# Two-layer backbone on eight cores: channel tiles in one block ahead of the prompt's attention, latent attention in pairs of units

## The chip, the cores and the metric

The kernel runs on the eight cores of one Trainium2 chip. Every core executes the same program on its own slice of the batch and all of the weights; the cores don't exchange anything. The metric is the device time of the slowest core in microseconds (us).

## What is computed

Two groups of tokens pass two layers of width 1024. A core has four prompt sequences of 256 tokens (h = 0, "the prompt") and one grid of 1024 latent tokens (h = 1, "the latents"), so 1024 tokens of each. Every sub-layer is modulated by a condition vector and ends in a residual and a layer norm.

```python
# layer 0
proj = modulate(x, shift, scale) @ w_in_a          # 512 Fourier channels, 8 q heads, 2 k, 2 v
f = fft2(f, over tokens and 64 channels).real
q, k = rms_norm(q), rms_norm(k)                    # latents: axial rope, cached keys and values
attn = softmax(q k^T / 8) v                        # prompt: 256 keys, latents: 1024 + 512
x = LN(alpha * x + gate * (concat(f, attn) @ w_out_a))
# layer 1: the same with a gated convolution in place of Fourier and attention
# both layers end in
x = LN(alpha * x + gate * ((silu(g) * a) @ w_down))   # a, g = conv3(modulate(x) @ w_up)
```

The kernel returns both groups' tokens and the prompt's keys and values.

## The kernel before

Activations lie with channels on the partitions: eight chunks of 128 channels by 1024 tokens. Each engine has its own instruction list, written by hand and in program order: `tensor_program`, `scalar_program`, `vector_program`, `gpsimd_program` and `sync_program`. Nothing reorders them. A step waits with `wait_ge` for named events of other engines. TensorE writes to eight banks of PSUM; `claim` makes it wait until the last readers of a bank are done with it. Weights come in five slots over GpSimd's DMA queue, each load in the order of `load_order()` as soon as its slot is free.

The order of the stages is: opening (modulation, the prompt's Fourier projection); `qkv_pass`, sixteen passes g of one token tile each (eight of the prompt, then eight of the latents); `attention_prompt`; `attention_sample`; from then on (335 us) the large products: `ffn_up`, `project`, `mixer_conv`.

In `qkv_pass` TensorE makes the queries, keys and values of a tile, ScalarE copies and squares them, VectorE and GpSimd normalise and rotate them (`heads`, `rotate`), TensorE turns them (`transposes`), VectorE moves the turned ones (`move_transposed`). Beside this run the Fourier transform over the tokens (`dft_prompt`, `dft_sample`), that over the channels (`dft_channels`), and the latents' Fourier projection (`f_tile(1, n, 7)`, eight tiles, all in bank 7), two tiles in each of passes 4 to 7 by `F1_AT`.

`attention_prompt` has sixteen units: scores of two key tiles, one exponential of 128 by 1024 on ScalarE (`exponential`), values, division by the sums on VectorE (`normalise`), two transposes (`turn_back`) and the copy to its place (`put_back`). The scores of unit u + 2 are issued ahead of the values of unit u, in two pairs of banks (0, 1 and 2, 3). Between the units stand by `FILL_AT` the last two transposes of the latents, their eight channel tiles (bank 6) and two slices of the modulation. The copy of a channel's first half out of PSUM is ScalarE's, that of its second half VectorE's.

`attention_sample` has 96 units: eight jobs (four pairs of heads by two blocks of 512 queries) of twelve key tiles. A unit is two score matmuls of 64 rows (they run side by side), one exponential and eight value matmuls. Units 1 to 56 also hold two (at units 12, 24, 36 and 48: six) matmuls of the prompt's output projection (`output_part`), whose results VectorE takes up in `output_half`, `output_square` and `output_sum`. Then follow the statistics (`stats_half`, `variance_half`, `root_first`) and the norm's eight chunks (`normalise_first`), in units counted from `OUT_END` = 56. At the end of a job come `normalise`, `turn_back`, `put_back`; values of jobs 0 to 5 and 7 are summed in banks 4 and 5, those of job 6 in 6 and 7. TensorE's `turn_back` of the last job stands ahead of `ffn_up`. Slices of the second layer's modulation are spread over the units by `ADA1_AT`.

`project` multiplies by an output matrix in eight tiles d. The sums of the block before (`mean_owed`, `squares_owed`) are issued after a tile. The very last projection is split in blocks of 512, 256 and 256 tokens. A norm of one projection is a generator; `step(norm)` in later loops does the next piece of it, as in `mixer_conv`.

Names of the profile: `psall` is PSUM, `x` and `h` are the tokens before and after modulation, but `x` also holds latents' queries and keys, exponentials and the prompt's transform; `actr` holds the prompt's queries and keys and later the inner activations; `convr` scratch, heads and sums; `slot` weights. L404 is TensorE's `mm`, L862 ScalarE's `activate`, L1120, L1123, L1126 and L1129 are VectorE's `tt`, `stt`, `ts` and `cp`.

## Time and profile before

| | before |
|---|---|
| median of 3 runs | 1670.93 us (1527.47 to 1789.79) |
| profiled execution, own time | 1525.2 us |
| its span, slowest core | 1523.6 us |
| spans of all cores | 1518.8 to 1523.6 us |
| busy share of the span: TensorE, VectorE, ScalarE, GpSimd | 94%, 69%, 43%, 32% |
| mean granted clock of TensorE, by core | 0.974 to 0.978 |
| chain that ended last, by engine | TensorE 85%, VectorE 6%, DMA 4%, ScalarE 3% |

The span runs from the first to the last instruction of the slowest core; the profiled execution's own time has 1.6 us more around it. A row of the timeline gives start and length in us, engine (PE is TensorE, DVE VectorE, ACT ScalarE, POOL GpSimd), line, operation, output and inputs, the shapes, the number of like instructions merged in it, and in brackets how long the engine was idle before and who released it. The granted clock is a share of 2.4 GHz; 0.5 is 1.2 GHz.

### The profile page before, as it was taken

Reading aid. Unit: us, or ns where it says so; the run is one execution under the profiler, and the core shown is the slowest. Engines: PE = TensorE matmul, PEld = TensorE weight load, DVE = VectorE, ACT = ScalarE, POOL = GpSimd, SP = SyncE. Lnnn points to the kernel's source line nnn. Section 1 sums busy time; section 2 is a strip of 40 time slices with the busy share of each in tenths; the row PEclk is TensorE's granted clock in tenths of the full one; section 3 lists DMA queues with packets and bytes.
Section 4 is the critical chain, followed back from the end, with each engine's and each line's share of the span. In section 5 each row is a group of like instructions: output and inputs, shape, how many; then the busy total and the mean of one; then the engine's idle time right before and its main releaser. Section 6 shows DMA issues by size and latency. Waiting matters only on the chain.

```text
span 1523.6 us, 22245 instructions; the slowest of 8 cores (1518.8 to 1523.6 us)
## 1 busy us (share of the span) xinstructions
PE 1425.9 (94%) x8322; PEld 683.5 (45%) x8322; DVE 1057.3 (69%) x1127; ACT 655.4 (43%) x730; POOL 487.2 (32%) x385
## 2 busy tenths in 40 slices
PE   1789789889999999999999999999999999999996
PEld 0345444444444444444444444444444444444465
DVE  0267744588777697999524977977998525999557
ACT  0344578774444333555312423424555313444324
POOL 1135403203444432444331004005344332354322
PEclk9999889889999999999999999999999999999998
DMA  9967637976444533444544335334444533579202
GB/s 192 241 141 114 100 57 127 145 147 125 83 71 83 100 66 56 82 71 77 103 78 73 71 63 98 62 57 77 75 79 79 96 66 65 109 136 187 45 29 83
DMA packets 39769, 145.03 MB, mean 95 GB/s; under 512 B 5360, under 2 KB 9968, under 8 KB 39408
## 3 DMA queue, kind: packets, MB, share of 16 engines
q0 software_dynamic: 29584, 122.57, 47.2%
q1 hardware_dynamic: 10080, 21.05, 4.6%
q8 instruction: 68, 1.11, 0.3%
q14 instruction: 37, 0.30, 0.1%
HBM read 252.52 MB, written 9.44 MB: 172 GB/s over the span
## 4 chain that ended last, share of the span: by engine, by line
PE 85%; DVE 6%; DMA 4%; ACT 3%; issue 2%; POOL 0%; DVEq 0%; ACTq 0%; POOLq 0%
PE psall L404 84%; DMA slot<-w_ada 3%; DVE convr L1120 2%; DVE x L1120 1%; ACT convr L862 1%; DMA slot<-w_qkv 1%; ACT x L862 1%; DVE convr L1243 0%; DVE h L1126 0%; DVE x L1123 0%; DVE h L1129 0%; PE psall L711 0%; ACT rstd L862 0%; DVE x L1129 0%; ACT actr L862 0%
## 5 line engine op out<-in xcount | busy, mean ns | idle before, releaser
L404 PE MATMUL psall<-h,slot 128*128 128x512 bf16 x3840 | 843.5, 380 | 0.4 <-issue 0.4
L404 PEld LDWEIGHTS psall<-h,slot 128*128 128x128 bf16 x3840 | 372.0, 98 | 441.7 <-issue 3.8
L1123 DVE SCALAR_TENSOR_TENSOR convr<-psall,vec,convr 128x1023 f32<-128x1023 f32 (+1 forms) x352 | 447.2, 1280 | 70.0 <-ACT convr L862 51.1
L862 ACT ACTIVATE convr<-psall,vec 128x1024 f32<-128x1024 f32 x176 | 196.0, 1114 | 295.4 <-POOL actr L1675 152.3
L404 PE MATMUL psall<-actr,slot 128*128 128x512 bf16 (+1 forms) x1378 | 294.5, 376 | 2.4 <-DVE x L1123 2.4
L1123 DVE SCALAR_TENSOR_TENSOR x<-psall,dv,x 128x1024 f32<-128x1024 f32 (+2 forms) x88 | 86.9, 991 | 207.9 <-PE psall L404 207.8
L1675 POOL TENSOR_TENSOR actr<-convr 128x1024 bf16<-128x1024 f32 x88 | 208.4, 2368 | 26.5 <-ACT convr L862 23.0
L404 PEld LDWEIGHTS psall<-actr,slot 128*128 128x128 bf16 x1378 | 134.7, 98 | 160.8 <-issue 3.4
L862 ACT ACTIVATE convr<-x 128x1024 f32<-128x1024 f32 (+2 forms) x72 | 62.2, 866 | 265.2 <-DVE x L1123 256.7
L1657 POOL DMA_DIRECT2D slot<-w_up x88 | 51.3, 583 | 384.2 <-PE psall L404 373.9
L1120 DVE TENSOR_TENSOR x<-x,rstd 128x1024 f32<-128x1024 f32 (+2 forms) x160 | 168.0, 1068 | 3.0 <-ACT rstd L862 0.5
L1733 POOL TENSOR_TENSOR convr<-convr 128x1024 f32<-128x1024 f32 (+2 forms) x60 | 125.1, 2085 | 115.3 <-ACT convr L862 101.9
L862 ACT ACTIVATE x<-psall,negb 128x1024 bf16<-128x1024 f32 x112 | 120.7, 1116 | 21.7 <-PE psall L404 21.3
L862 ACT ACTIVATE convr<-convr 128x1024 f32<-128x1024 f32 (+1 forms) x120 | 99.3, 827 | 16.9 <-DVE convr L1123 15.2
L404 PE MATMUL psall<-slot,h 128*128 128x512 bf16 (+1 forms) x384 | 80.3, 366 | 15.3 <-DMA slot<-w_f 7.2
L404 PE MATMUL psall<-x 128*128 128x65 bf16 (+1 forms) x960 | 77.1, 248 | 9.4 <-ACT x L862 8.9
L862 ACT ACTIVATE convr<-psall 128x640 f32<-128x640 f32 (+2 forms) x56 | 39.2, 731 | 93.0 <-PE psall L404 77.4
L1120 DVE TENSOR_TENSOR convr<-convr,x 128x1024 f32<-128x1024 f32 (+5 forms) x60 | 62.9, 1048 | 6.6 <-DVE x L1123 2.0
L404 PEld LDWEIGHTS psall<-x 128*128 128x128 bf16 (+1 forms) x960 | 40.6, 101 | 59.6 <-issue 58.0
L862 ACT ACTIVATE h<-x,dv 128x1024 bf16<-128x1024 f32 x40 | 49.3, 1232 | 38.7 <-DVE x L1120 38.7
L404 PEld LDWEIGHTS psall<-slot,h 128*128 128x128 bf16 x384 | 37.7, 101 | 50.9 <-issue 25.6
L404 PE MATMUL psall<-actr,x 128*128 128x256 bf16 (+2 forms) x458 | 56.1, 281 | 0.1
(84 smaller groups left out, 749.2 us busy)
## 6 DMA issues: line engine op xcount, KB each, us to landing
slot<-w_up POOLq DMA_DIRECT2D x88, 512.0 KB, 5.6
slot<-w_ada POOLq DMA_DIRECT2D x32, 768.0 KB, 10.6
slot<-w_down POOLq DMA_DIRECT2D x25, 704.0 KB, 7.2
slot<-w_conv POOLq DMA_DIRECT2D x16, 768.0 KB, 7.5
x<-xT SPq DMA_DIRECT2D x16, 512.0 KB, 13.8
slot<-w_out POOLq DMA_DIRECT2D x16, 512.0 KB, 5.6
yT<-x SPq DMA_DIRECT2D x8, 512.0 KB, 5.7
x<-w_down POOLq DMA_DIRECT2D x5, 704.0 KB, 14.4
```

Source lines behind the costliest of these rows:

```text
L404: return pe.e.matmul(*a, **k)
L862: return act.e.activation(out=out, in_=in_, func=func, scale=scale, bias=bias)
L1120: return dve.e.tensor_tensor(out=out, in0=in0, in1=in1, op=op)
L1123: return dve.e.scalar_tensor_tensor(out=out, in0=in0, scalar=scalar, in1=in1, op0=op0, op1=op1)
L1657: pool.e.dma_start(out=slots[SLOT_OF[name]][:, 0:n], in_=src).then_inc(*C.inc("slot%d_in" % SLOT_OF[name], "w", *name))
L1675: return pool.e.tensor_tensor(out=out, in0=in0, in1=in1, op=ALU.mult)
L1733: pool.e.tensor_tensor(out=sacc[:, 0:n], in0=zsq[0][:, 0:n] if d == 1 else sacc[:, 0:n], in1=zsq[d % 2][:, 0:n], op=ALU.add).then_inc(*C.i ...
```

## The change

- The latents' eight Fourier tiles are spread one, two, two, three over passes 4 to 7 instead of two each, the first of a pass now behind its transposes in pass 4.
- The eight channel tiles of the latents leave the space between the prompt's units and stand ahead of its first scores (`tiles_end`), in banks 0 to 3, with the transposes of tile 6 in their middle. ScalarE copies six of the eight halves, VectorE the second halves of channels 0 and 2. The last two modulation slices (`last_slices`) and the transposes of tile 7 stand after the first two scores. The prompt's values use four banks in turn instead of three (`4 + u % 4` in place of `prompt_bank(u)`, on all engines).
- `attention_sample` on TensorE goes in pairs: scores of units u + 2 and u + 3, values of u and u + 1, then what else the two units hold. Two modulation slices move from units 22 and 46 to 20 and 44. The second half of the statistics comes one unit later, the root and the eight chunks of the norm three units later. VectorE's division at the end of a job stands ahead of that unit's output work.
- In `project` with blocks of 256 tokens the owed sums are issued after tile 1 instead of tile 0. In `mixer_conv` ScalarE and VectorE do four steps of the norm in a chunk instead of three.

```diff
@@ -98,7 +98,7 @@
...
 SCALE_IN = (2, 3, 3, 3, 4, 4, 4, 5)
-F1_AT = {4: (0, 1), 5: (2, 3), 6: (4, 5), 7: (6, 7)}
+F1_AT = {4: ((), (0,)), 5: ((1,), (2,)), 6: ((3,), (4,)), 7: ((5,), (6, 7))}
@@ -159,10 +159,8 @@
...
 ADA_AT.update({10 + i: 8 + i for i in range(6)})
-FILL_AT = {0: ("tr", 6), 2: ("ch", 0, 0), 3: ("ch", 0, 1), 5: ("ch", 1, 0), 6: ("ch", 1, 1), 8: ("ch", 2, 0),
-           9: ("ch", 2, 1), 11: ("ch", 3, 0), 12: ("ch", 3, 1), 14: ("tr", 7), 15: ("mod",)}
 UNITS = 96
-ADA1_AT = {6: 0, 14: 1, 22: 2, 30: 3, 38: 4, 46: 5, 52: 6, 56: 7, 60: 8, 62: 9, 64: 10, 68: 11, 72: 12, 74: 13, 78: 14,
+ADA1_AT = {6: 0, 14: 1, 20: 2, 30: 3, 38: 4, 44: 5, 52: 6, 56: 7, 60: 8, 62: 9, 64: 10, 68: 11, 72: 12, 74: 13, 78: 14,
@@ -330,12 +328,6 @@
...
-    def tr_bank(h, i):
-        return 6 if h == 1 and i >= 6 else 4 + i % 2
...
-    def prompt_bank(jb):
-        return (4, 5, 7)[jb % 3]
@@ -444,7 +436,7 @@
...
         def transposes(h, i):
-            b = tr_bank(h, i)
+            b = 4 + i % 2
@@ -521,7 +513,7 @@
...
                 qkv_tile(h, i, ADA_AT.get(g))
-                for n in F1_AT.get(g, ())[0:1]:
+                for n in F1_AT.get(g, ((), ()))[0]:
@@ -530,7 +522,7 @@
...
                     transposes((g - 2) // 8, (g - 2) % 8)
-                for n in F1_AT.get(g, ())[1:]:
+                for n in F1_AT.get(g, ((), ()))[1]:
@@ -615,8 +607,9 @@
...
                     ins.then_inc(*C.inc("pe_done", "pr", l, h, which, b, d))
-                    mean_owed()
-                    squares_owed()
+                    if n > 256 or d > 0:
+                        mean_owed()
+                        squares_owed()
@@ -680,7 +673,7 @@
...
                         keys = pT[u % 4][:, a * 512 + n * nq + t * 128:a * 512 + n * nq + (t + 1) * 128]
-                        ins = mm(bank(prompt_bank(u))[:, 65 * (2 * a + t):65 * (2 * a + t) + 65], keys,
+                        ins = mm(bank(4 + u % 4)[:, 65 * (2 * a + t):65 * (2 * a + t) + 65], keys,
@@ -706,33 +699,38 @@
...
             nt = jobs_of(h)[jb][2] // 128
-            ot = bank(prompt_bank(jb) if h == 0 else value_bank(jb)).bitcast(BF16)
+            ot = bank(4 + jb % 4 if h == 0 else value_bank(jb)).bitcast(BF16)
...
-        def fill(kind, *which):
-            if kind == "tr":
-                transposes(1, *which)
-            elif kind == "ch":
-                dft_channels(1, *which, 6)
-            else:
-                claim([6], ("modlast",))
-                for s in (14, 15):
-                    ada_mms(0, s, bank(6)[:, 6 * s - 84:6 * s - 78], s == 14)
+        def tiles_end():
...
+            for c in range(4):
+                dft_channels(1, c, 0, 2 * (c % 2))
+                dft_channels(1, c, 1, 2 * (c % 2) + 1)
+                if c == 1:
+                    transposes(1, 6)
...
+        def last_slices():
...
+            claim([6], ("modlast",))
+            for s in (14, 15):
+                ada_mms(0, s, bank(6)[:, 6 * s - 84:6 * s - 78], s == 14)
...
         def attention_prompt():
+            tiles_end()
...
             scores(0, 1, 1)
+            last_slices()
+            transposes(1, 7)
             for u in range(16):
-                claim([prompt_bank(u)], ("attn", 0, u))
+                claim([4 + u % 4], ("attn", 0, u))
...
                     turn_back(0, u - 1)
-                if u in FILL_AT:
-                    fill(*FILL_AT[u])
@@ -768,31 +766,31 @@
...
             scores(1, 1, 1)
-            for u in range(UNITS):
-                if u + 2 < UNITS and (u == 1 or u % 12 != 1):
-                    scores(1, u + 2, u % 2)
-                g0, g1, g2 = OUT_SPAN[u]
+            for u in range(0, UNITS, 2):
+                if u + 2 < UNITS:
+                    scores(1, u + 2, 0)
+                    scores(1, u + 3, 1)
...
                     jb = u // 12
+                    g0, g1, g2 = OUT_SPAN[u]
...
                     output_part(g1, g2)
-                    if jb > 0:
-                        scores(1, u + 3, (u + 1) % 2)
...
                     raw = 0
-                    values_sample(u)
-                else:
-                    values_sample(u)
-                    output_part(g0, g2)
-                if u in ADA1_AT:
-                    ada_mms(1, ADA1_AT[u], bank(value_bank(u // 12))[:, 300 + 6 * raw:306 + 6 * raw], False)
-                    raw += 1
-                if u >= 72 and u % 12 == 3:
+                values_sample(u)
+                values_sample(u + 1)
+                if u >= 72 and u % 12 == 2:
                     turn_back(1, u // 12 - 1)
-                if u in (OUT_END + 5, OUT_END + 8):
-                    stats_half(0 if u == OUT_END + 5 else 1)
+                for v in (u, u + 1):
+                    if v % 12 != 0:
+                        output_part(OUT_SPAN[v][0], OUT_SPAN[v][2])
+                    if v in ADA1_AT:
+                        ada_mms(1, ADA1_AT[v], bank(value_bank(v // 12))[:, 300 + 6 * raw:306 + 6 * raw], False)
+                        raw += 1
+                    if v in (OUT_END + 5, OUT_END + 9):
+                        stats_half(0 if v == OUT_END + 5 else 1)
@@ -927,14 +925,14 @@
...
                 if h == 0:
-                    for n in F1_AT.get(g, ())[0:1]:
+                    for n in F1_AT.get(g, ((), ()))[0]:
...
                         *C.inc("act_done", "Gb", 0, i))
-                    for n in F1_AT.get(g, ())[1:]:
+                    for n in F1_AT.get(g, ((), ()))[1]:
@@ -944,17 +942,20 @@
...
-            for u in range(17):
-                if u < 16:
-                    exponential(0, u)
-                kind, *which = FILL_AT.get(u - 1, (None,))
-                if kind == "ch" and which[1] == 0:
-                    c = which[0]
-                    act.wait_ge("bd", 1, c, 0)
-                    activate(hh[1][:, c, 0:512], bank(6), AF.Copy).then_inc(*C.inc("act_done", "fo", 1, c, 0))
-                if kind == "mod":
-                    act.wait_ge("ada", 0, 15)
-                    activate(mod[:, 0, 84:96], bank(6)[:, 0:12], AF.Copy).then_inc(*C.inc("act_done", "modlast"))
+            for c in range(4):
+                b = 2 * (c % 2)
+                act.wait_ge("bd", 1, c, 0)
+                activate(hh[1][:, c, 0:512], bank(b), AF.Copy).then_inc(*C.inc("act_done", "fo", 1, c, 0))
+                if c % 2 == 1:
+                    act.wait_ge("bd", 1, c, 1)
+                    activate(hh[1][:, c, 512:513], bank(b + 1)[:, 0:1], AF.Copy)
+                    activate(hh[1][:, c, 513:1024], bank(b + 1)[:, 511:0:-1], AF.Copy).then_inc(
+                        *C.inc("act_done", "fo", 1, c, 1))
+            exponential(0, 0)
+            act.wait_ge("ada", 0, 15)
+            activate(mod[:, 0, 84:96], bank(6)[:, 0:12], AF.Copy).then_inc(*C.inc("act_done", "modlast"))
+            for u in range(1, 16):
+                exponential(0, u)
@@ -1041,7 +1042,7 @@
...
                 exponential(1, u)
-                if u == OUT_END + 10:
+                if u == OUT_END + 13:
@@ -1054,7 +1055,7 @@
...
                 activate(y, u, AF.Identity, scale=vslice("convc", 8 + c, 1)).then_inc(*C.inc("act_done", "cmid", h, c))
-                for _ in range(3):
+                for _ in range(4):
@@ -1230,7 +1231,7 @@
...
         def move_transposed(h, i):
-            ptr = bank(tr_bank(h, i)).bitcast(BF16)[:, 0:768].rearrange("p (m n) -> p m n", n=128)
+            ptr = bank(4 + i % 2).bitcast(BF16)[:, 0:768].rearrange("p (m n) -> p m n", n=128)
@@ -1315,13 +1316,20 @@
...
             heads(15)
+            move_transposed(1, 6)
+            for c in (0, 2):
+                dve.wait_ge("bd", 1, c, 1)
+                b = bank(2 * (c % 2) + 1)
+                cp(hh[1][:, c, 512:513], b[:, 0:1])
+                cp(hh[1][:, c, 513:1024], b[:, 511:0:-1]).then_inc(*C.inc("dve_done", "fo", 1, c, 1))
+            move_transposed(1, 7)
...
                 dve.wait_ge("o", 0, jb)
-                o4 = bank(prompt_bank(jb))[:, 0:260].rearrange("p (a t n) -> p a t n", a=2, n=65)
+                o4 = bank(4 + jb % 4)[:, 0:260].rearrange("p (a t n) -> p a t n", a=2, n=65)
@@ -1343,7 +1351,7 @@
...
             j, q0, nq, _ = jobs_of(h)[jb]
-            b = prompt_bank(jb) if h == 0 else value_bank(jb)
+            b = 4 + jb % 4 if h == 0 else value_bank(jb)
@@ -1463,14 +1471,6 @@
...
                     put_back(0, jb - 1)
-                kind, *which = FILL_AT.get(jb - 1, (None,))
-                if kind == "tr":
-                    move_transposed(1, *which)
-                if kind == "ch" and which[1] == 1:
-                    c = which[0]
-                    dve.wait_ge("bd", 1, c, 1)
-                    cp(hh[1][:, c, 512:513], bank(6)[:, 0:1])
-                    cp(hh[1][:, c, 513:1024], bank(6)[:, 511:0:-1]).then_inc(*C.inc("dve_done", "fo", 1, c, 1))
@@ -1546,6 +1546,8 @@
...
                     put_back(1, u // 12 - 1)
+                if u % 12 == 11:
+                    normalise(1, u // 12)
@@ -1556,13 +1558,11 @@
...
                     total_sums(0, 0, "mix", 0, 0, T)
-                if u in (OUT_END + 6, OUT_END + 9):
+                if u in (OUT_END + 6, OUT_END + 10):
                     variance_half(0 if u == OUT_END + 6 else 1)
-                at = u - OUT_END - 11
+                at = u - OUT_END - 14
...
                     normalise_first(at // 3)
-                if u % 12 == 11:
-                    normalise(1, u // 12)
@@ -1584,7 +1584,7 @@
...
                 tt(actT[:, c, :], pair(wc_pair(c, 2)), y, ALU.mult).then_inc(*C.inc("dve_done", "cact", h, c))
-                for _ in range(2 if c > 0 else 3):
+                for _ in range(3):
```

## Rows read from the trace of the kernel before

**Rows 1.** the page, first line.

```profile
span 1523.6 us, 22245 instructions; the slowest of 8 cores (1518.8 to 1523.6 us)
```

**Rows 2.** windows: length; busy (count) PE, PEld, DVE, ACT, POOL; PEclk, DMA share, GB/s.

```profile
168.00:180.00 12.00, 6.51 (x62) 3.55 (x63) 8.49 (x18) 5.53 (x9) 4.61 (x6) 0.52 0.87 133
200.00:212.00 12.00, 9.49 (x121) 4.57 (x119) 3.04 (x19) 6.83 (x8) 1.12 (x2) 0.61 0.50 76
314.00:322.00 8.00, 6.04 (x101) 3.65 (x99) 7.31 (x7) 8.00 (x9) 0.53 (x1) 1.00 1.03 172
335.00:1524.00 1189.00, 1171.55 (x5586) 547.12 (x5584) 883.55 (x809) 471.58 (x464) 397.40 (x285) 0.99 0.46 83
```

**Rows 3.** timeline: start, length, what (idle before); passes 4 to 6.

```profile
90.37 2.29 PE L404 MATMUL psall<-slot,h 128*128 128x512 bf16 x5 [3.17 <-DVE h L1126]
...
109.08 3.18 PE L404 MATMUL psall<-slot,h 128*128 128x512 bf16 x14 [0.37 <-ACT actr L862]
```

**Rows 4.** timeline, from the last passes into the prompt's attention.

```profile
168.59 3.11 ACT L862 ACTIVATE x<-psall,negb 128x1024 bf16<-128x1024 f32 x3
...
173.05 1.53 POOL L1701 TENSOR_TENSOR convr<-convr 128x640 f32<-128x640 f32 x1 [1.97 <-DVE convr L1120]
...
174.75 1.03 DVE L1120 TENSOR_TENSOR convr<-convr 128x512 bf16<-128x512 f32 x2 [1.85 <-ACT x L862]
...
177.23 0.61 DVE L1129 COPY x<-psall 128x512 bf16<-128x512 bf16 x2
...
178.02 1.06 PE L404 MATMUL psall<-actr,cbfs 128*128 128x511 bf16 x3
...
183.25 0.74 DVE L1129 CAST h<-psall 128x1 bf16<-128x1 f32 x2
...
185.33 3.12 ACT L862 ACTIVATE x<-psall,negb 128x1024 bf16<-128x1024 f32 x3
```

**Rows 5.** timeline, end of the prompt's attention, start of the latents'.

```profile
199.18 0.79 PE L454 MATMUL psall<-cbfs,convr 128*128 128x128 bf16 x6 [0.59 <-DVE convr L1335]
...
202.20 1.42 PE L404 MATMUL psall<-scT,slot 128*128 128x2 bf16 x48 [1.58 <-DVE x L1129]
...
204.49 2.12 ACT L862 ACTIVATE x<-psall,negb 128x1024 bf16<-128x1024 f32 x2 [0.60 <-PE psall L404]
```

**Rows 6.** timeline, latents' attention with output matmuls, boundary after unit 23.

```profile
239.68 0.38 PE L711 MATMUL psall<-cbfs,convr 128*128 128x128 bf16 x4 [1.59 <-DVE convr L1120]
...
239.90 0.81 PE L404 MATMUL psall<-h,slot 128*128 128x512 bf16 x3
...
240.65 0.98 PE L404 MATMUL psall<-x 64*128 64x512 bf16 x18
...
241.46 0.60 PE L404 MATMUL psall<-h,slot 128*128 128x512 bf16 x2
...
241.99 0.74 PE L404 MATMUL psall<-x 64*128 64x512 bf16 x10
...
242.48 4.42 ACT L862 ACTIVATE x<-psall,negb 128x1024 bf16<-128x1024 f32 x4 [0.23 <-PE psall L404]
```

**Rows 7.** timeline, second half of the latents' attention.

```profile
298.41 1.15 ACT L862 ACTIVATE rstd<-rstd,epsln 128x1024 f32<-128x1024 f32 x1 [3.32 <-DVE rstd L1123]
...
300.88 1.23 DVE L1120 TENSOR_TENSOR rstd<-rstd 128x1024 f32<-128x1024 f32 x1 [2.56 <-ACT rstd L862]
...
333.67 0.17 DVE L1129 COPY mod<-psall 128x6 f32<-128x6 f32 x1 [1.24 <-PE psall L404]
```

**Rows 8.** timeline, last projection.

```profile
1470.08 2.56 PE L404 MATMUL psall<-actr,h 128*128 128x256 bf16 x22
...
1492.07 0.60 PE L404 MATMUL psall<-convr,cbfs 128*128 128x256 bf16 x2 [2.61 <-DVE convr L1120]
...
1492.51 4.23 PE L404 MATMUL psall<-actr,h 128*128 128x256 bf16 x22
...
1511.26 0.48 DVE L1123 SCALAR_TENSOR_TENSOR x<-psall,dv,x 128x256 f32<-128x256 f32 x1 [1.39 <-PE psall L404]
```

## The prediction

> **What bounds the kernel now.** I read the page's first line, then the stages as windows, then the chain of waits to see which engine carries each stage, and then the timeline where the diff's lines run. The execution's span is 1523.6 us on the slowest core [rows 1] and its own time 1525.2. From 335 us on TensorE is busy in 1171.55 of 1189 us at full clock [rows 2]: nothing that leaves TensorE's instructions alone can win there, except at the very end. All parts of the change but two act before 335 us. There no engine is full all the time; TensorE, ScalarE and VectorE hand work to each other, and where TensorE waits long its clock is granted at half (0.52 of full in 168 to 180, 0.61 in 200 to 212) [rows 2]. So I follow the waits, part by part, in the clock of this execution. The three times shown are 1527.47, 1670.93 (their median) and 1789.79; the profiled execution stands 0.1% under the lowest and 8.7% under the median. My sum and my predicted time are for an execution like the profiled one. Set against the median, the same shift would read 1664.6; but the three lie 262 us apart, which nothing in the change moves.
>
> **Part 1, the latents' Fourier tiles (F1_AT).** In pass 4 TensorE stands 3.17 us before the first of them, since VectorE is still modulating the latents [rows 3]. The new order puts the pass's prompt transform and the six transposes there (about 0.9 us of work by my estimate; six transposes alone take 0.79 at half clock [rows 5]) and drops that pass's wait of 0.37 us for the bank [rows 3]. Against this, pass 7 now has two tiles directly after each other in bank 7: the second waits for ScalarE's copy, about 0.9 us (bounds: the 0.37 seen with work between, and 1.3, work and wait together). Net -0.4 to -0.9; I take **-0.6**. Bounds 0 and -1.3: later passes are bound by the ScalarE-VectorE chain, which moves forward with the tiles or not at all.
>
> **Part 2, the prompt's attention.** Before: the first exponential starts at 168.59, and the latents' first at 204.49 [rows 4, 5]. Three exponentials take 3.12 us, one each 1.00 [rows 4], so sixteen need 16.1; the rest is fills and waits. After: eight channel tiles and transposes of tile 6 go first. ScalarE's copies are no obstacle, VectorE's are. The copy of the second half of channel 0 is written behind the last heads, which wait for GpSimd's rotation: it ends at 174.58, the two heads' products at 175.78 [rows 4]. Then the move of tile 6 (0.61) and the copy (0.74) [rows 4]: 177.15. Only now may TensorE write bank 1 again; three tiles stand before it, at half clock, 1.0 each (1.06 seen) [rows 4], then scores (0.6, plus 0.1 to start): the first exponential at **180.95**, 12.4 later than before. Behind TensorE's first two scores stand 48 modulation matmuls (1.42) and six transposes (0.79) [rows 5], then the third scores 0.6: the third exponential at 184.6. Thirteen more starts at 1.00 and 1.11 for the last give 198.7. Nothing stands between the units now: three units took 5.0 us with two fills among them, against 3.1 of exponentials. At the end remain the values, the division, two transposes and the first scores: 2.1 us, instead of 6.0 with the transposes and slices among them. The latents' first exponential comes at 200.8: **-3.7**. Four banks instead of three cost and bring nothing, since the put-back had long been done where ScalarE set the pace. Bounds: -6 (clock full throughout, no late copy), +2 (VectorE's copies and GpSimd's rotation another 5 us late).
>
> **Part 3, clock and weights at the start of the latents' part.** 200 to 212 runs at 0.61 of full clock, with 9.49 us of matmul busy [rows 2]. Without the stop of 1.58 and the slack around it [rows 5] the clock should stay up; and the slots of the last two modulation slices come free 20 us earlier. I take **-1.0**, bounds 0 and -2.
>
> **Part 4, units in pairs while the output projection runs (units 1 to 56).** Before, a unit takes 1.10 us (four exponentials in 4.42, of which the last counts 1.11): 0.53 for two output matmuls (241.46 to 241.99), 0.57 left for scores and eight values. Three outputs take 0.75 (239.90 to 240.65), so one is 0.22 and the change from full rows to 64 rows costs 0.09. Scores and sixteen values take 0.81 (240.65 to 241.46), so eight values are 0.24 and the scores 0.33, with 0.1 of change in them again [rows 6]. A pair saves one change each way: TensorE's work falls from 2.20 to **2.00 us a pair**. But the second scores of a pair need the second exponential of the pair before. Follow one loop: pair k-1's exponentials start at s; both are done at s + 1.00 + 1.11; some 0.15 later, the lag I take for a waiting matmul, the second scores start; then 0.33 + 0.48 of values + 0.97 of four outputs with the change, and 0.49 from scores to exponential (241.99 to 242.48) [rows 6]: 4.53 for two pairs, 2.27 a pair, a trifle over 2.20. So the saving turns into a wait of 0.27 on TensorE. Some 24 pairs stand in this loop: about +1.6. At the four unit-12 boundaries six outputs and the turn give TensorE more than the loop, so 0.2 each is kept: -0.8. Sum **+0.8**. Bounds: -5.6 (28 pairs at 2.00, no loop) and +3 (each modulation slice lengthens the loop in full). The division moved ahead of VectorE's output work costs nothing: at the second boundary it came late (1.59 of wait [rows 6]), but now the same output work stands between it and the put-back, for which the next values wait.
>
> For a pair's wait of 0.27 the row to go by is 314 to 322, where TensorE waits once a unit and is busy in 6.04 of 8 us: clock 1.00 [rows 2]. So no clock is lost in the sum. The Trainium skill (TensorE: Matmul & The Clock Gate, "A second HAM failure mode: psum-queue depth-cycling") says the opposite may happen: frequent micro-idles between groups that cycle through PSUM banks make the clock swing between its levels. It is the third rival.
>
> **Part 5, the latents' second half.** Before, ScalarE stops 3.32 us ahead of the norm's logarithm, because it asks for the variance after unit 66; asked after 69, it computes instead [rows 7]. Yet the end isn't ScalarE's. From 300.88 VectorE works through eight normalised chunks of some 3.4 us, two divisions and two put-backs almost without rest until 1.24 us before 333.67 [rows 7]. The second statistics come one unit later and both pairs' values stand before them, while total_sums now stands behind the division and ahead of the put-back: the variance, and with it this chain, starts about 1.4 later. The 1.24 of rest absorbs it: **+0.1**. TensorE will wait some 2 us for the turn of job 6, hidden under the same chain. Bounds -1.5 and +2.
>
> **Part 6, the last projection.** With 256 columns, sums owed from the block before now follow the second tile. Before, TensorE stood 2.61 us there and then ran 22 matmuls at half clock, 4.23 instead of 2.56 [rows 8]: 4.3 at stake. But the first block's sums come a tile (2.4) later too, and VectorE, behind which TensorE's wait stood, ends its own total some 2 us later. What is left is mostly the rest VectorE had before its last product (1.39 [rows 8]) and a little of the same kind before the one ahead of it: **-1.9**, bounds 0 and -4.3. Four norm steps a chunk instead of three in the conv mixers fall under TensorE [rows 2], as do the moved modulation slices (the same number, in other units): 0, at worst +2 if VectorE runs late.
>
> **Sum:** -0.6 - 3.7 - 1.0 + 0.8 + 0.1 - 1.9 = -6.3; 1525.2 - 6.3 = **1518.9**.
>
> **Rivals.** (1) *The pairs' loop doesn't bind*, since the waiting matmuls start sooner than I take; part 4 becomes -5.6: 1512.5. For it: each term of the loop is small and 2.27 is near 2.20. Against: the exponential's 1.11 is firm. (2) *The block in front of the prompt's attention gives nothing*: VectorE's copies or the clock cost another 3.7 us: 1522.6; if part 6 gives nothing either, 1524.5. For it: everything in the block hangs on one late rotation. It holds also the case that the change isn't what it says: the transposes of tile 6 split the block and wait for VectorE's heads, so it is not one block. (3) *Slower: the clock falls in the pairs.* Place: the output stretch, 205 to 280. At half clock a pair's 2.00 becomes 3.3 to 3.5 (by 4.23 to 2.56), 1.2 more than 2.27. Six such pairs eat the whole forecast; with half of the 28 it is +17 and 1536; all 28 would give 1552. For it: regular idle of 12% and half clock around 205 already [rows 2]. Against: 314 to 322.
>
> **Chances.** Forecast 0.45, rival 1 0.18, rival 2 0.27, rival 3 0.10. The predicted time is the forecast's. The range takes in rivals 1 and 2 and part of the bounds: 1509 to 1529; above lies rival 3, below only all bounds at once. About 2% (1494.7 and 1555.7) is what a measurement of this kernel can tell from no change. Faster than that needs 30 us, more than all bounds together give: 0.01. Slower needs 30, rival 3 in nearly every pair plus another loss: 0.03. Within: 0.96.
>
> **What would show it.** Right: first prompt exponential near 180, the latents' first near 200; a steady pair of 2.25 to 2.3 us with 0.27 of TensorE's idle in it, released by ScalarE; ScalarE without the 3.32 stop but VectorE without rest before ffn_up, which starts at 330 to 331; no 2.61 stop in the last projection, and the last product some 2 us nearer the end of its matmuls. Wrong: pairs at 2.0 to 2.1; half clock inside 215 to 280; a third exponential after 188; TensorE idle in the conv mixers.

## The result

The changed kernel takes 1537.48 us in the median of 4 runs (1536.10 to 1538.39). Against the executions of the kernel before at 1527.5 the ratio is **1.0068, 95% interval 1.0050 to 1.0085**; in this document a median is of all executions of a kernel and a ratio with its interval of the undisturbed ones alone, so before's median beside it, 1599.24, with two disturbed ones in it (1670.93 and 1789.79), is not used. The forecast was 1518.9 with a range up to 1529: the time lies above the range, and the change, forecast 6 us faster, costs 10.

The first line of the page of after answers to [rows 1], and the windows below to [rows 2] (the same columns):

```profile
span 1534.6 us, 22242 instructions; the slowest of 8 cores (1526.5 to 1534.6 us)
```

```profile
168.00:180.00 12.00, 5.45 (x32) 2.29 (x33) 6.49 (x11) 3.40 (x8) 3.33 (x4) 0.57 0.81 132
200.00:212.00 12.00, 10.61 (x118) 5.19 (x118) 1.60 (x10) 9.74 (x10) 0.00 (x0) 0.73 0.00 1
215.00:280.00 65.00, 58.16 (x774) 30.05 (x776) 30.57 (x43) 49.84 (x48) 23.87 (x16) 1.00 0.69 119
335.00:1534.00 1199.00, 1171.12 (x5576) 545.35 (x5574) 881.69 (x791) 471.52 (x464) 399.55 (x285) 0.99 0.45 81
```

TensorE's busy time behind 335 us is what it was (1171.12 against 1171.55), but the stretch is 10 us longer. So the loss is mostly idle time of TensorE in the large products, exactly where nothing was expected. Here is the front on after's slowest core, which answers to [rows 4, 5 and 7]: first exponential of the prompt, of the latents, and TensorE's last turn with the first product of `ffn_up` behind it.

```profile
179.26 1.12 ACT L860 ACTIVATE x<-psall,negb 128x1024 bf16<-128x1024 f32 x1
...
199.36 2.12 ACT L860 ACTIVATE x<-psall,negb 128x1024 bf16<-128x1024 f32 x2 [2.21 <-PE psall L396]
...
331.61 0.58 PE L704 MATMUL psall<-cbfs,convr 128*128 128x128 bf16 x4 [3.55 <-DVE convr L1121]
331.99 2.34 PE L396 MATMUL psall<-h,slot 128*128 128x512 bf16 x5
```

Before, `ffn_up` began at 335.1 on the core shown, now at 332.0. One core is a poor witness: the cores of one execution differ at this start by 3.0 us before (332.3 to 335.4) and by 6.5 us after (325.9 to 332.4), and in their spans by 5 and 8. So I took the starts of the same instructions on all eight cores of each profiled execution and averaged them (us; "mixer" is the time from VectorE's first to its last gated product in each of the two conv mixers, seven chunks):

| mean over 8 cores | latents' first exponential | ffn_up starts | mixer, prompt | mixer, latents | last gated product to the end | span |
|---|---|---|---|---|---|---|
| before | 202.4 | 333.9 | 72.5 | 72.5 | 501.7 | 1521.1 |
| after | 199.7 | 330.2 | 79.9 | 80.0 | 499.9 | 1531.6 |

After is 3.7 us ahead when the large products start, loses **7.4 us in each mixer**, and wins 1.8 in the last projection; 1.1 more are lost between `ffn_up`'s start and the first gated product: +10.5 of span altogether.

These 1.1 go with the clock. In after `ffn_up` begins at half clock on all eight cores; before, it did so on three of eight. From its start to the first gated product the three took 500.8 to 501.5 us, the other five 499.5 to 499.8. Here are the first 4 us of it in after (slowest core) and before (core 1, one of the five), with the columns of [rows 2]:

```profile
332.00:336.00 4.00, 4.00 (x12) 1.50 (x11) 3.38 (x23) 0.00 (x0) 0.00 (x0) 0.50 1.03 352
334.80:338.80 4.00, 4.00 (x22) 1.80 (x19) 3.46 (x23) 0.33 (x1) 0.00 (x0) 1.00 0.95 296
```

What happens in a mixer chunk is plain in the timeline of after, VectorE and then ScalarE and TensorE over the same microseconds:

```profile
860.12 1.23 DVE L1121 TENSOR_TENSOR actr<-psall,convr 128x1024 bf16<-128x1024 f32 x1 [0.17 <-DVE convr L1124]
...
862.39 0.81 DVE L1127 TENSOR_SCALAR x<-x,vec 128x1024 f32<-128x1024 f32 x1
863.11 2.55 DVE L1121 TENSOR_TENSOR x<-x,rstd 128x1024 f32<-128x1024 f32 x2
865.58 0.81 DVE L1127 TENSOR_SCALAR x<-x,vec 128x1024 f32<-128x1024 f32 x1
868.01 1.23 DVE L1121 TENSOR_TENSOR convr<-psall,convr 128x1024 f32<-128x1024 f32 x1 [1.62 <-ACT convr L860]
...
873.41 1.23 DVE L1121 TENSOR_TENSOR actr<-psall,convr 128x1024 bf16<-128x1024 f32 x1 [0.17 <-DVE convr L1124]
```

```profile
862.57 1.24 ACT L860 ACTIVATE h<-x,dv 128x1024 bf16<-128x1024 f32 x1 [5.39 <-DVE x L1121]
865.75 1.24 ACT L860 ACTIVATE h<-x,dv 128x1024 bf16<-128x1024 f32 x1 [1.95 <-DVE x L1121]
866.90 1.00 ACT L860 ACTIVATE convr<-psall 128x1024 f32<-128x1024 f32 x1
...
869.38 11.88 PE L396 MATMUL psall<-h,slot 128*128 128x512 bf16 x48 [2.78 <-DVE convr L1121]
```

The fourth step of ScalarE in a chunk is a write of h. It waits for the norm's sum that VectorE ends just before 865.7, takes 1.24 us, and only behind it comes ScalarE's copy of the convolution's result for the next chunk, 1.00 us. VectorE's first product of the next chunk needs that copy: VectorE rests 1.62 us. The chunk lasts 13.3 us (VectorE's gated product, the rows that write `actr`, starts at 860.12 and at 873.41) where TensorE needs 10.36 (72.5 / 7). TensorE has some slack and then stands: on this core 1.21, 2.78 and 1.42 us in the prompt's mixer, 0.88, 2.79 and 2.79 in the latents'. TensorE idles for VectorE, VectorE for ScalarE, and ScalarE for VectorE.

### The profile page after: what moved, and what is told of

It reads as the page before. It is cut to its first block, busy times and chain, and to the rows that moved or that the text cites. A ratio compares the mean times of both kernels' runs of the same rounds, so it can differ in the third digit from the quotient of the medians.

```text
span 1534.6 us, 22242 instructions; the slowest of 8 cores (1526.5 to 1534.6 us)
## 1 busy us (share of the span) xinstructions
PE 1421.8 (93%) x8322; PEld 683.2 (45%) x8322; DVE 1056.3 (69%) x1123; ACT 651.9 (42%) x734; POOL 490.5 (32%) x385
## 4 chain that ended last, share of the span: by engine, by line
PE 76%; DVE 12%; ACT 4%; DMA 4%; issue 4%; POOL 0%; DVEq 0%; ACTq 0%; POOLq 0%
PE psall L396 75%; DMA slot<-w_ada 4%; DVE x L1121 4%; DVE convr L1121 3%; ACT convr L860 2%; DVE convr L1124 1%; ACT x L860 1%; DVE actr L1121 1%; DVE x L1124 1%; DVE h L1127 0%; DVE convr L1244 0%; ACT rstd L860 0%; DVE x L1127 0%; PE psall L704 0%; DVE rstd L1121 0%
## 5 line engine op out<-in xcount | busy, mean ns | idle before, releaser
L1124 DVE SCALAR_TENSOR_TENSOR x<-psall,dv,x 128x1024 f32<-128x1024 f32 (+2 forms) x88 | 86.9, 990 | 201.0 <-PE psall L396 200.8
L860 ACT ACTIVATE x<-psall,negb 128x1024 bf16<-128x1024 f32 x112 | 116.3, 1117 | 28.9 <-PE psall L396 28.5
L396 PE MATMUL psall<-slot,h 128*128 128x512 bf16 (+1 forms) x384 | 79.7, 364 | 12.3 <-DMA slot<-w_f 6.4
L396 PE MATMUL psall<-x 128*128 128x65 bf16 (+1 forms) x960 | 69.1, 247 | 17.9 <-ACT x L860 14.1
```

Of the source, the lines that this page charges most:

```text
L396: return pe.e.matmul(*a, **k)
L860: return act.e.activation(out=out, in_=in_, func=func, scale=scale, bias=bias)
L1124: return dve.e.scalar_tensor_tensor(out=out, in0=in0, scalar=scalar, in1=in1, op0=op0, op1=op1)
```

## The experiments

The comparisons are with the kernel before on the same chip; its median there was 1526.5 us (e1 to e4), 1526.8 (e5 to e8) and 1527.6 (e9, e10).

### e1: the changed kernel with the norm steps of before

```diff
 # mixer_conv, ScalarE
-                for _ in range(4):
+                for _ in range(3):
 # mixer_conv, VectorE
-                for _ in range(3):
+                for _ in range(2 if c > 0 else 3):
```

> The changed kernel with the conv mixers' norm steps as before (three a chunk on ScalarE; on VectorE one inside a chunk and two behind it). Theory A (the fourth step costs the time: VectorE's sum in a chunk rises above TensorE's, and ScalarE's last h stands ahead of its copy): the two mixers lose 2 x 8.4 us of the changed trace, so 1537.5 - 16.8 = 1520.7, and the rest of the change is a gain of 6 to 7 against before. Theory B (the steps cost at most 2 as predicted, and the mixers are slower for another reason, such as weights or work shifted by the earlier stages): 1535 to 1538, with the waits in the mixers still there.

1523.13 us, ratio 0.9972 (0.9962 to 0.9982). The mixers take 72.5 and 72.2 us again, the mean span is 1517.7. Undoing this one part turns the loss into a gain: the norm steps cost 14 to 15 us (14.4 by the medians, 14.7 by the ratios), and the rest of the change wins 3.4 (4.3 by the ratio). Theory A holds; its size was 2.4 us too large, since a mixer loses 7.4 on the mean of the cores and not 8.4.

### e2: the kernel before with four norm steps

The same two lines the other way round, in the kernel before.

> The kernel before with four norm steps a chunk in the conv mixers and nothing else changed. Theory A: 1527.5 + 16.8 = 1544, slower by 1.1%, with a period of 13.3 us in the first chunks of a mixer instead of 10.36. Theory B: 1527.5 to 1529.5.

1539.19 us, ratio 1.0082 (1.0066 to 1.0098), +12.7; mixers 79.8 and 80.0. The part does it alone, whatever comes in front. The size expected was too large by 4 us. The same rest is there, before VectorE's first product and behind the same two writes of ScalarE:

```profile
869.10 1.24 ACT L862 ACTIVATE h<-x,dv 128x1024 bf16<-128x1024 f32 x1 [1.95 <-DVE x L1120]
870.25 1.00 ACT L862 ACTIVATE convr<-psall 128x1024 f32<-128x1024 f32 x1
...
871.35 1.22 DVE L1120 TENSOR_TENSOR convr<-psall,convr 128x1024 f32<-128x1024 f32 x1 [1.62 <-ACT convr L862]
```

Two readings remained. VectorE has more norm work in a chunk and is simply too slow for TensorE's 10.36; or its work would do, and the rest is what breaks it.

### e3: a step of ScalarE behind its copy (a miss)

```diff
 # mixer_conv, ScalarE, changed kernel: behind the copy y <- pair
+                if c > 0:
+                    step(norm)
 ...
-                for _ in range(4):
+                for _ in range(3 if c > 0 else 4):
```

> The changed kernel, four steps a chunk, but ScalarE's fourth step stands behind its copy of the next chunk out of PSUM instead of ahead of it. VectorE's instructions are the same. If the hand-off makes part of the loss (VectorE's last sum, ScalarE's h, ScalarE's copy, VectorE's product in one row; 1.62 us of VectorE's idle a chunk), the period falls from 13.3 to about 11.7 us, the loss in a mixer from 8.4 to about 4, and the time to 1528 to 1529. If VectorE's own sum alone makes it, 1537 as the changed kernel.

1536.52 us, ratio 1.0063 (1.0045 to 1.0081): nothing gained. Taken at face value this speaks against the hand-off. But ScalarE's generator has two steps for each h, and one of them is empty. The row shows that I moved the empty one, since h still stands ahead of the copy:

```profile
868.03 1.24 ACT L860 ACTIVATE h<-x,dv 128x1024 bf16<-128x1024 f32 x1 [1.95 <-DVE x L1123]
869.18 1.00 ACT L860 ACTIVATE convr<-psall 128x1024 f32<-128x1024 f32 x1
```

So e3 tested nothing. Changing the steps of one engine alone (four on ScalarE and three on VectorE, or the reverse) wasn't tried: as I read the code, the two lists would wait for each other for good.

### e5: the h really behind the copy

```diff
 # against e3
-                for _ in range(3 if c > 0 else 4):
+                for _ in range(3):
```

> The changed kernel, with ScalarE's order in the conv mixers shifted by one step from the second chunk on: the write of h that stood ahead of its copy of the convolution's result now stands behind it (in the run e3 the step that went behind the copy was the empty one of each pair, as its trace shows, so e3 did not test this). Theory A, hand-off: VectorE's rest of 1.62 us ahead of u in each long chunk comes from that h (1.24 us) and the copy (1.00 us) in a row behind VectorE's own sum; with it gone a long chunk lasts VectorE's own 11.7 us instead of 13.3, and the four or so long chunks of each of two mixers give back 6 to 10 us: 1527 to 1530.5. Theory B, VectorE's work alone sets the period and the rest only moves elsewhere: 1536 to 1537, period of 13.3 us kept.

1523.09 us, ratio 0.9971 (0.9957 to 0.9985), the same as e1, though VectorE still does four steps a chunk. Theory A holds and was too cautious: I had left 1.2 us a chunk for VectorE's extra work, and it costs nothing. VectorE, then ScalarE:

```profile
861.82 2.55 DVE L1123 TENSOR_TENSOR x<-x,rstd 128x1024 f32<-128x1024 f32 x2
864.28 0.81 DVE L1129 TENSOR_SCALAR x<-x,vec 128x1024 f32<-128x1024 f32 x1
865.00 1.22 DVE L1123 TENSOR_TENSOR convr<-psall,convr 128x1024 f32<-128x1024 f32 x1
```

```profile
861.27 1.24 ACT L860 ACTIVATE h<-x,dv 128x1024 bf16<-128x1024 f32 x1 [5.39 <-DVE x L1123]
862.42 1.00 ACT L860 ACTIVATE convr<-psall 128x1024 f32<-128x1024 f32 x1
864.46 1.24 ACT L860 ACTIVATE h<-x,dv 128x1024 bf16<-128x1024 f32 x1 [1.04 <-DVE x L1123]
```

The copy ends 1.6 us before VectorE asks for it, and VectorE goes from its norm straight into its product. A long chunk lasts VectorE's own 11.58 us (gated products at 858.82, 870.41 and 881.99). That is still slower than TensorE's 10.36, yet TensorE never waits in the mixer, and both mixers take 72.5. The reason is in the whole, not in the chunk. The norm has a fixed number of steps; four a chunk only puts them earlier, and the chunks behind them are short (the product at 892.1 is followed by one at 899.0). With e5's start shifted onto e1's (836.9 to 836.1), VectorE is at most 3.4 us late against e1 (892.1 less 0.8 against 887.9), and TensorE can run at least that far ahead. In the changed kernel the rests come on top: with its start shifted likewise (833.9 to 836.1) VectorE is 5.1 us late at its third product and 8.5 at its fourth, and the slack is gone.

### e4: the owed sums alone

```diff
 # project, in the kernel before, blocks of 256
-                    mean_owed()
-                    squares_owed()
+                    if n > 256 or d > 0:
+                        mean_owed()
+                        squares_owed()
```

> The kernel before with the owed sums of 256-token blocks behind the second tile, alone. As predicted in part 6: -1.9 us, 1525.6. Rivals: the whole 4.3 us of stop and half clock comes back (1523), or nothing, as VectorE's delay eats it (1527.5). The comparison of times can hardly tell 2 us; the trace's last projection (from its first matmul to the end) decides.

1524.84 us, ratio 0.9986 (0.9976 to 0.9996), -1.7 to the median of before beside it and -2.1 by the ratio; the last projection is 1.5 us shorter on the mean of the cores (500.1 against 501.7 in the tables). In place of the stop of 2.61 us [rows 8] three short ones stand, 2.3 us together, and what was saved is the half clock: behind them 11 matmuls take 1.36 us, where 22 took 4.23 before:

```profile
1485.54 2.56 PE L404 MATMUL psall<-actr,h 128*128 128x256 bf16 x22 [0.61 <-DVE x L1124]
1488.81 2.56 PE L404 MATMUL psall<-actr,h 128*128 128x256 bf16 x22 [0.70 <-DVE x L1124]
1492.36 0.60 PE L404 MATMUL psall<-convr,cbfs 128*128 128x256 bf16 x2 [0.99 <-DVE convr L1121]
1492.81 1.36 PE L404 MATMUL psall<-actr,x 128*128 128x256 bf16 x11
```

### e6 and e7: the pairs taken out, and put in alone

e6 is e1 with `attention_sample` of before (unit by unit, slices at 22 and 46, root at +10); e7 is the kernel before with the pairs, their slices and their root. The core of e6:

```diff
-            for u in range(0, UNITS, 2):
-                if u + 2 < UNITS:
-                    scores(1, u + 2, 0)
-                    scores(1, u + 3, 1)
+            for u in range(UNITS):
+                if u + 2 < UNITS and (u == 1 or u % 12 != 1):
+                    scores(1, u + 2, u % 2)
```

> The changed kernel with three norm steps in the mixers, and the latents' attention unit by unit as before (with its two modulation slices and its root where they stood). What is left of the change is the block of the channel transforms, F1 spread and the owed sums. Against 1523.1 us with pairs (e1). Theory A, pairs cost: by landmarks of the two traces the stretch from the latents' first exponential to the ffn's start grew from 130.6 to 132.6 us with pairs, 2.4 us of it the wait for a modulation slice; so without pairs 1520.5 to 1521.5. Theory B, pairs are neutral or gain, the lead of the block being lost elsewhere: 1523 or more.

> The kernel before with the pairs alone (and their slices and root), nothing else of the change. Against 1526.5 us of the kernel before. Theory A: pairs cost +2.0 us, so 1528 to 1529. Theory B, neutral or a gain: 1526.5 or less. The prediction's Parts 4 and 5 had +0.9 for it.

e6: 1521.79 us, ratio 0.9967 (0.9956 to 0.9978). e7: 1526.25 us, ratio 1.0002 (0.9992 to 1.0012). The two don't agree with one theory: taking the pairs out gains 1.3 (0.8 by the ratios, whose intervals overlap), putting them in costs nothing that can be measured. My +2.0, read from one core of each trace, was wrong; the means over eight cores give 131.5 us from the latents' first exponential to `ffn_up` for before, 130.6 for e7, 131.3 for e6 and 132.0 for e1. Such a mean is itself uncertain by about 1 us: e4, whose kernel is before's up to the last projection, has its latents' first exponential at 201.4 where before has 202.4. And `ffn_up`'s start is too early a mark. In all seven traces with pairs (after, e1, e3, e5, e7, e8, e9) it begins at half clock on all eight cores, in the five without (before, e2, e4, e6, e10) on two to five of eight; from there to the first gated product the pairs take 501.2 to 501.5 us, the single units 500.1 to 500.8. So the pairs lose about 0.9 us behind that mark, a cost that the prediction put at nothing. The pairs as changed are neutral within about 1 us.

### e8: modulation slice 2 at unit 26

In after TensorE has one long stop in the output stretch, for the transfer of a modulation slice that was moved from unit 22 to unit 20. The row of the timeline, and the waits of TensorE in the window 205 to 280 (engine, tile and line, releaser: us in total, times, longest), where it is the only DMA:

```profile
231.29 0.74 PE L396 MATMUL psall<-scT,slot 128*128 128x2 bf16 x24 [2.40 <-DMA slot<-w_ada]
```

```profile
PE psall L396 <- ACT x L860: 3.8, 10, 0.4
PE psall L396 <- DMA slot<-w_ada: 2.4, 1, 2.4
PE psall L396 <- DVE h L1130: 1.3, 1, 1.3
```

```diff
-ADA1_AT = {6: 0, 14: 1, 20: 2, 30: 3, ...
+ADA1_AT = {6: 0, 14: 1, 26: 2, 30: 3, ...
```

> The kernel of e1 (pairs, block, three norm steps) with modulation slice 2 at unit 26 instead of unit 20. Theory A, the 2.40 us for which TensorE waits at 231.3 us for the transfer of that slice, and 1.28 us at the boundary behind it, are real delay: 1520 to 1521. Theory B, they are hidden, since the exponentials of ScalarE set the end of the stretch or the wait comes back at another slice: 1523, as e1.

1520.75 us, ratio 0.9958 (0.9945 to 0.9971), 2.4 under e1 (2.1 by the ratios), and 130.3 us for the latents' part instead of 132.0. Theory A. The intervals of e1 and e8 overlap, and e8's mean span is only 0.5 us shorter; but the same edit on top of e5 (e9, below) gives 3.2 us by the medians, 2.4 by the ratios and 1.7 of mean span. So the gain is shown by two comparisons together, its size roughly. In after the transfer is issued at 222.3, right behind the matmuls of the slice before, and takes 8.9 us; six units later it has landed. The first values behind the boundary then wait 1.81 us instead of 1.28, so part comes back there:

```profile
239.34 0.64 PE L396 MATMUL psall<-x 128*128 128x65 bf16 x16 [1.81 <-DVE h L1130]
```

### e9 and e10: the whole change mended, and the block alone

e9 is the changed kernel with both edits, e5's order and e8's slice. e10 is the kernel before with the block of channel tiles and `F1_AT` only; it is e6 with the sums of before.

> The whole change (block, pairs, four norm steps, owed sums) with two lines mended: ScalarE's write of h behind its copy (as e5) and modulation slice 2 at unit 26 (as e8). Theory A, both losses are independent of each other and there is no third: e5's 1523.1 less the 2.4 us of e8 against e1, so 1520 to 1521.5. Theory B, VectorE's 11.6 us chunks still cost something that e5's comparison with e1 was too coarse to show: 1522 or more.

> The kernel before with the block of the channel transforms and F1 spread over the prompt's groups, nothing else: latents unit by unit, three norm steps, owed sums as before. Against 1526.8 us of before. The prediction's Parts 1 and 2 gave it -4.3 us; the difference of e6 and e4 (4.98 less 2.1) gives -2.9: theory A, the block alone gains 2.5 to 4.3, so 1522.5 to 1524.3; theory B (the prediction's rival that the block gives nothing, the rest of e6's gain being chance): 1526 or more.

e9: **1519.93 us** (1519.40 to 1522.45), ratio **0.9955 (0.9942 to 0.9969)**: faster than both kernels, and 1 us from the forecast.

```profile
span 1519.0 us, 22104 instructions; the slowest of 8 cores (1513.5 to 1519.0 us)
```

e10: 1524.07 us, ratio 0.9994 with a wide interval (0.9966 to 1.0021), since one execution took 1538.70 where six took 1522.88 to 1524.42; by itself it decides nothing. Its trace shows the gain, 2.8 us at the latents' first exponential and 3.3 at `ffn_up`. Over all traces that exponential comes at 201.4 to 202.6 us without the block (four traces) and at 199.2 to 200.6 with it (eight), 2.4 us apart on average:

| mean over 8 cores | latents' first exponential | ffn_up starts | mixer, prompt | mixer, latents | last gated product to the end | span |
|---|---|---|---|---|---|---|
| e1 (three steps) | 199.2 | 331.2 | 72.5 | 72.2 | 499.8 | 1517.7 |
| e2 (before, four steps) | 202.2 | 334.6 | 79.8 | 80.0 | 500.4 | 1535.8 |
| e3 (empty step moved) | 199.8 | 331.2 | 80.3 | 79.4 | 499.8 | 1532.2 |
| e4 (before, late sums) | 201.4 | 332.9 | 72.5 | 72.5 | 500.1 | 1518.7 |
| e5 (h behind the copy) | 199.9 | 331.3 | 72.5 | 72.5 | 499.8 | 1517.7 |
| e6 (e1, single units) | 199.6 | 330.9 | 72.5 | 72.2 | 500.2 | 1516.7 |
| e7 (before, pairs) | 202.6 | 333.2 | 72.5 | 72.2 | 501.8 | 1521.7 |
| e8 (e1, slice at 26) | 200.6 | 330.9 | 72.5 | 72.2 | 499.8 | 1517.2 |
| e9 (both edits) | 199.6 | 329.3 | 72.5 | 72.5 | 500.1 | 1516.0 |
| e10 (before, block) | 199.6 | 330.6 | 72.5 | 72.2 | 501.7 | 1517.6 |

## Why the prediction was wrong, point by point

**The step that failed** is the last sentence of Part 6: "Four norm steps a chunk instead of three in the conv mixers fall under TensorE [rows 2] ...: 0, at worst +2 if VectorE runs late." It cost 14.4 us (e1 against after), and 12.7 put alone into the kernel before (e2). The sentence argued from a share: 1171.55 of 1189 us busy. That says what TensorE does, not how far it can run ahead of its consumer. The work did fall under TensorE, as e5 shows; what didn't is the order of the two lists, in which ScalarE's h, behind VectorE's own last sum, came ahead of the copy for which VectorE waited next. The prediction's own method for the pairs, to follow one loop through every engine and wait, was not used on the chunk. It would have given 1.24 + 1.00 us of ScalarE behind VectorE's sum, against the 0.81 that VectorE has left to do.

**The same sentence, second half:** "as do the moved modulation slices (the same number, in other units)" at 0. One cost 2 to 3 us (e8 against e1, e9 against e5). The number of matmuls is the same, but a slice is also a transfer, and its slot comes free at a time that didn't move with it.

**Part 1** (-0.6). The order changed as described: the stop of 3.17 us [rows 3] before the first tile is 0.16 now. But 2.66 us of waiting for VectorE's copy of the prompt's keys (the cast into `convr`) stand ahead of the pass's transposes, two matmul groups in front of it, which the prediction didn't name:

```profile
88.75 0.49 PE L446 MATMUL psall<-cbfs,convr 128*128 128x128 bf16 x6 [2.66 <-DVE convr L1130]
89.09 1.67 PE L396 MATMUL psall<-slot,h 128*128 128x512 bf16 x7
90.92 0.38 PE L396 MATMUL psall<-slot,h 128*128 128x512 bf16 x1 [0.16 <-DVE h L1127]
```

What the part is worth alone was not measured.

**Part 2** (-3.7). The bank that VectorE's copy gives back late is there, as said, but comes free at 175.84 instead of 177.15:

```profile
175.84 2.77 PE L396 MATMUL psall<-actr,cbfs 128*128 128x511 bf16 x9 [3.35 <-DVE h L1130]
```

The first exponentials come at 179.26 and 199.36, forecast 180.95 (the terms given for it add up to 180.85) and 200.8. On the mean of the cores the gain of Parts 1 and 2 is 2.7 to 2.8 us (after and e10) instead of 4.3: right in kind, a third too large. One likely reason is that it was set against the 204.49 of the slowest core [rows 5], where the eight average 202.4; that isn't shown.

**Part 3** (-1.0). The granted clock in 200 to 212 rose from 0.61 [rows 2] to 0.73, less than "should stay up". Its value wasn't isolated.

**Part 4** (+0.8). The best part. Four exponentials and the gap to the next pair take 4.54 us (257.53 to 262.07); 4.53 was forecast. TensorE waits for ScalarE in every second pair only, but for 0.38. The clock in 215 to 280 is 1.00, so rival 3 fell. The +0.8 by itself was not measured.

```profile
257.53 4.14 ACT L860 ACTIVATE x<-psall,negb 128x1024 bf16<-128x1024 f32 x4 [0.47 <-PE psall L396]
...
259.80 0.98 PE L396 MATMUL psall<-x 64*128 64x512 bf16 x18 [0.38 <-ACT x L860]
...
262.07 2.12 ACT L860 ACTIVATE x<-psall,negb 128x1024 bf16<-128x1024 f32 x2 [0.40 <-PE psall L396]
```

The Trainium skill (TensorE: Matmul & The Clock Gate, "A second HAM failure mode: psum-queue depth-cycling") describes such short, regular waits between groups as a danger for the clock; this case's trace doesn't agree in this stretch, since with waits of 0.38 us the granted clock stayed at 1.00.

**Part 5** (+0.1). ScalarE's stop ahead of the logarithm (3.32 [rows 7]) is gone. VectorE has no rest of 1.24 us any more ahead of the last turn. The 2 us that TensorE was to wait, hidden, for the turn of job 6 aren't there; it waits 3.55 us for that of the last job instead, and `ffn_up` behind it begins at half clock, the 1.1 us above that no part of the sum has. With the right slice the latents' part takes 130.3 (e8) and 129.7 (e9) against 131.5, a gain of 1.2 to 1.8, of which the half clock takes 1.0 back: Parts 3 to 5 together gain under 1 us, forecast 0.1.

**Part 6, the sums** (-1.9). -1.8 in the table for after, -1.5 for e4 and e9, -2.1 by e4's ratio.

**The sum.** The forecast's -6.3 stood against 1525.2 and gave 1518.9; e9 measures 1519.93. That nearness is in part luck. e9 has two mends that the prediction didn't know, and one of them gives back a loss that it had put at 0. On the mean of the cores e9 is 5.1 us ahead of before (1516.0 against 1521.1): 2.8 at the latents' first exponential, 0.8 from there to the first gated product, 1.5 in the last projection. So Parts 1 and 2 were about 1.5 too large. By its ratio e9 gains 6.9. Rivals 1 and 2 did not happen. The rival that ended on the slower side was the wrong one: it put the danger in the pairs, while "TensorE idle in the conv mixers" stood only in the list of what would prove the forecast wrong, with 2 us as its price.

## What to carry to other kernels

Where two engines run one generator step by step, the number of steps in a loop body is also an order: look which instruction then stands last in each list, what it waits for, and who needs the next one. That an engine is busy 98% of a stretch bounds what can be won there, not what can be lost; cost an added step against the consumer's loop, period by period. And follow a moved weight slice through its transfer: ask when its buffer comes free, not only when its matmuls run.

## What the runs showed of the hardware

After an idle of 2.78 us TensorE was granted 0.54 of its clock for some 3 us, nearly all of them at the level of 1.2 GHz: matmuls of 512 columns started 0.43 us apart instead of 0.216. On the core shown that happened once in each mixer of after. The idles of 1.21 and 1.42 us did not do it, and of the two of 2.79 us in the latents' mixer only the second did. The windows (as above):

```profile
862.00:866.50 4.50, 4.50 (x22) 1.84 (x19) 4.28 (x5) 1.99 (x2) 0.53 (x1) 1.00 0.31 40
869.40:872.40 3.00, 3.00 (x8) 1.09 (x9) 2.68 (x3) 1.08 (x1) 0.00 (x0) 0.54 0.03 5
872.40:880.00 7.60, 7.60 (x37) 3.43 (x35) 7.01 (x7) 2.19 (x2) 0.53 (x1) 1.00 0.09 7
```

The length of the idle doesn't decide it: cores 0, 4 and 5 of the same execution had two idles of 2.78 to 2.79 us in each mixer and kept full clock. Here is core 0, and its clock behind the first long idle:

```profile
864.71 10.52 PE L396 MATMUL psall<-h,slot 128*128 128x512 bf16 x48 [2.78 <-DVE convr L1121]
878.01 6.20 PE L396 MATMUL psall<-h,slot 128*128 128x512 bf16 x28 [2.78 <-DVE convr L1121]
```

```profile
864.70:867.70 3.00, 2.99 (x14) 1.36 (x15) 2.68 (x3) 1.10 (x1) 0.00 (x0) 1.00 0.02 5
```

Set beside the core shown first, the half clock made the 48 matmuls 1.4 us longer (11.88 against 10.52), and the next idle 1.4 us shorter (1.42 against 2.78): TensorE would have waited for VectorE anyway, and the prompt's mixer takes 79.8 us on both cores. Only where no long idle followed did a fall cost its 1.4 us: the latents' mixer takes 80.8 to 80.9 us on cores 1, 3 and 7, which fell behind their last long idle, and 79.4 on the other five; the prompt's takes 81.2 on core 2, for the same reason, and 79.7 to 79.8 on the other seven. The other surprise is how far the cores part: the latents' first exponential of one execution of after starts between 197.9 and 201.7 us on cores that run the same program. A difference of 2 us read from one core, as mine for the pairs, is no evidence.
